# The first norm's weight and bias on the transposed rows, a new chunk order, two split last slots, two output banks

### What is the reference?

```python
mix_out = jnp.einsum("btd,de->bte", merged, w_out[l])
h = layer_norm(ALPHA * h + mix_out, ln1_g[l], ln1_b[l])
...
# peer_retrieve: per token 8 heads, each the best 16 of 128 x 128 keys
q = jnp.einsum("nd,de->ne", h, w_q).reshape(N, PEER_HEADS, 2, PEER_HALF)
s = jnp.einsum("nhpd,hpkd->nhpk", q, sub_keys)
sv, si = lax.top_k(s, PEER_TOPK)
comb = (sv[:, :, 0, :, None] + sv[:, :, 1, None, :]).reshape(N, PEER_HEADS, PEER_TOPK * PEER_TOPK)
cv, ci = lax.top_k(comb, PEER_TOPK)
...
# peer_experts: u and v are gathered rows, wc the softmax of the chosen sums
z = jax.nn.gelu(jnp.einsum("cd,ced->ce", hc, u))
ffn = jnp.einsum("ce,ced->cd", wc * z, v)
...
h = layer_norm(ALPHA * h + ffn, ln2_g[l], ln2_b[l])
```

### Which lines change?

The first norm now gives only the normalised rows (`xn`). They are transposed, and the weight and the bias are applied while the transposed rows are copied out of PSUM, in chunks of 64 columns, by ScalarE and VectorE. For that, weight and bias are brought into columns by eight small products behind the output product, and ScalarE copies these columns (`lncol`) out. The untransposed rows (`h1`) are made afterwards. Output product and query product take their chunks in the order 0, 1, 4, 5, 2, 3, 6, 7. The copy of the joined statistics and the step that adds epsilon go; epsilon comes in as the bias of the square root. The first index is written ahead of the sums of pairs. The last two slots are gathered as `u`, `u`, `v`, `v`. The weighted `v` goes to two banks of 256 columns, whose statistics are taken apart, and the output is stored in four parts. The warming products of TensorE change from (16, 8, 16, 3, 8) to (16, 0, 10, 8).

The diff, without the declarations of tiles and semaphores:

```diff
@@ -78,7 +78,11 @@
-WARM = (16, 8, 16, 3, 8)
+WARM = (16, 0, 10, 8)
+
+SPLIT_SLOTS = 2
+
+ROW_ORDER = (0, 1, 4, 5, 2, 3, 6, 7)
@@ -93,7 +97,8 @@
           + [("yb", k) for k in range(POOL_GROUPS)] + [("ya", k) for k in range(C)]
-          + [(f"q{n}", k) for n in range(len(PIECES)) for k in range(len(PIECES[n]) * C // 2)])
+          + [(f"q{n}", k // (2 // len(PIECES[n]))) for n in range(len(PIECES))
+             for k in ROW_ORDER if k % (2 // len(PIECES[n])) == 0])
 POS = {name: i for i, name in enumerate(STREAM)}
@@ -292,8 +301,12 @@
         MGT_BANK, PST_BANK, H1T_BANK = (0, 1), (1, 2), (2, 0)
-        Q_BANK, QT_BANK, S_BANK, F_BANK = (3, 0, 2), (4, 1, 3), (5, 6, 4), 7
+        Q_BANK, QT_BANK, S_BANK, F_BANK = (3, 0, 2), (4, 1, 3), (5, 6, 4), (7, 1)
+        LNCOL_BANK = 6
         QUARTERS = HD // 2
+
+        def ln1_column(i, k):
+            return lncol[:, i, k % (C // 2), k // (C // 2):k // (C // 2) + 1]
@@ -351,11 +364,13 @@
             stream(STREAM[POS[("xp", 0)]:])
-            sp.wait_ge(out_ready, 2)
-            for half in range(2):
-                sp.dma_start(out_d[:, half * HD:(half + 1) * HD], final[half * OWN:(half + 1) * OWN, :])\
-                    .then_inc(out_stored, 16)
-            sp.wait_ge(out_stored, 32)
+            for part in range(2):
+                sp.wait_ge(out_ready, part + 1)
+                for half in range(2):
+                    at = part * QUARTERS
+                    sp.dma_start(out_d[:, half * HD + at:half * HD + at + QUARTERS],
+                                 final[half * OWN:(half + 1) * OWN, at:at + QUARTERS]).then_inc(out_stored, 16)
+            sp.wait_ge(out_stored, 64)
@@ -372,7 +387,7 @@
-            pool.wait_ge(h1_ready, 2)
+            pool.wait_ge(h1_ready, 1)
             for copy in range(2):
@@ -385,17 +400,17 @@
                     pool.wait_ge(v_used, j - BUFS + 1)
-                if j < SLOTS - 1:
+                if j < SLOTS - SPLIT_SLOTS:
                     G.indirect_dma_start(uv[:, j % BUFS, :], None, uv_d,
...
                         .then_inc(uv_in[j % BUFS], 16)
-                else:
-
-                    rows = uv_d.rearrange("e (h d) -> (e h) d", h=2)
-                    for half, arrived in enumerate((uv_in[j % BUFS], last_v_in)):
-                        G.indirect_dma_start(uv[:, j % BUFS, half * D:(half + 1) * D], None, rows,
-                                             bass.IndirectOffsetOnAxis(ap=last_idx[:, half:half + 1], axis=0))\
-                            .then_inc(arrived, 16)
+            rows = uv_d.rearrange("e (h d) -> (e h) d", h=2)
+            for half in range(2):
+                for i in range(SPLIT_SLOTS):
+                    slot = (SLOTS - SPLIT_SLOTS + i) % BUFS
+                    G.indirect_dma_start(uv[:, slot, half * D:(half + 1) * D], None, rows,
+                                         bass.IndirectOffsetOnAxis(ap=last_idx[:, half, i:i + 1], axis=0))\
+                        .then_inc(last_v_in[i] if half else uv_in[slot], 16)
@@ -590,35 +605,44 @@
             pe.wait_ge(mgt_act, 1)
-            pe.wait_ge(mgt_dve, 1)
             pe.wait_ge(wo_in, 16 * C)
             merged_rows = chunk_of(mgt)
-            for k in range(C):
-                last = halves(O_BANK, merged_rows(k), wo[:, k, :], False, k == C - 1)
+            for k in ROW_ORDER:
+                if k == C // 4:
+                    pe.wait_ge(mgt_dve, 1)
+                last = halves(O_BANK, merged_rows(k), wo[:, k, :], False, k == ROW_ORDER[-1])
             last.then_inc(o_done, 1)
+
+            pe.wait_ge(lnh_in, 32)
+            for i in range(2):
+                for j in range(HD // P):
+                    last = mm(ps[:, LNCOL_BANK, (i * HD // P + j) * 2:(i * HD // P + j + 1) * 2],
+                              lnh[:, 0, i, j * P:(j + 1) * P], ident[:, 0:P:OWN], start=True, stop=True)
+            last.then_inc(lncol_done, 1)
             keep_warm(WARM[1], S_BANK[0])
...
             keep_warm(WARM[2], S_BANK[0])
-            square_transposes(H1T_BANK, h1, h1t_done, ready=h1_ready)
-            keep_warm(WARM[3], S_BANK[0])
-            pe.wait_ge(h1t_act, 1)
-            pe.wait_ge(h1t_dve, 1)
+            square_transposes(H1T_BANK, xn, h1t_done, ready=xn_ready)
             h1_rows = chunk_of(h1t)
...
                 width, at = HEAD_COLS * len(rounds), HEAD_COLS * rounds[0]
-                for k in range(C):
+                for k in ROW_ORDER:
                     per = 2 // len(rounds)
+                    if n == 0:
+                        copy = k % (C // 4) + 2 * (k >= C // 2) + 1
+                        pe.wait_ge(h1t_act if k in ROW_ORDER[:C // 2] else h1t_dve, copy)
                     name = (f"q{n}", k // per)
...
                         last = mm(ps[half * OWN:(half + 1) * OWN, Q_BANK[n], 0:width], h1_rows(k),
-                                  ring[:, ring_slot(name), col:col + width], start=k == 0, stop=k == C - 1)
+                                  ring[:, ring_slot(name), col:col + width], start=k == ROW_ORDER[0],
+                                  stop=k == ROW_ORDER[-1])
                     if k % per == per - 1:
@@ -635,14 +659,24 @@
-            mm(ps[:, F_BANK, :], alpha_ident[:, :], h1[:, :], start=True, stop=False)
+            pe.wait_ge(h1_ready, 1)
+            for part, bank in enumerate(F_BANK):
+                mm(ps[:, bank, 0:QUARTERS], alpha_ident[:, :], h1[:, part * QUARTERS:(part + 1) * QUARTERS],
+                   start=True, stop=False)
             for j in range(SLOTS):
                 pe.wait_ge(diag_ready, j + 1)
-                if j == SLOTS - 1:
-                    pe.wait_ge(last_v_in, 16)
-                halves(F_BANK, diag[:, j % 2, :], uv[:, j % BUFS, D:2 * D], False, j == SLOTS - 1).then_inc(v_used, 1)
+                if j >= SLOTS - SPLIT_SLOTS:
+                    pe.wait_ge(last_v_in[j - SLOTS + SPLIT_SLOTS], 16)
+                for part, bank in enumerate(F_BANK):
+                    for half in range(2):
+                        at = D + half * HD + part * QUARTERS
+                        last = mm(ps[half * OWN:(half + 1) * OWN, bank, 0:QUARTERS], diag[:, j % 2, :],
+                                  uv[:, j % BUFS, at:at + QUARTERS], start=False, stop=j == SLOTS - 1)
+                    if part == 0 and j == SLOTS - 1:
+                        last.then_inc(first_done, 1)
+                last.then_inc(v_used, 1)
                 if SLOTS - 9 < j < SLOTS - 3:
-                    keep_warm(WARM[4], X_BANK[0])
+                    keep_warm(WARM[3], X_BANK[0])
             pe.wait_ge(pst_ready, 2)
@@ -856,11 +890,17 @@
                 act.wait_ge(nvar_ready, n + 1)
-                S_.activation(nstat[:, n, 7:8], nstat[:, n, 6:7], ACT.Sqrt).then_inc(nsd_ready, 1)
-
+                S_.activation(nstat[:, n, 7:8], nstat[:, n, 6:7], ACT.Sqrt, bias=eps[:, 0:1]).then_inc(nsd_ready, 1)
+
+            act.wait_ge(lncol_done, 1)
+            S_.activation(lncol.rearrange("p i j h -> p (i j h)"), ps[:, LNCOL_BANK, 0:2 * C], ACT.Copy).then_inc(lncol_ready, 1)
             half_deviation(0)
             act.wait_ge(h1t_done, 1)
-            S_.activation(h1t[:, 0:QUARTERS], ps[:, H1T_BANK[0], 0:QUARTERS], ACT.Copy).then_inc(h1t_act, 1)
+            act.wait_ge(lncol_ready, 1)
+            for k in ROW_ORDER[:C // 2]:
+                at = k % (C // 2) * P + k // (C // 2) * OWN
+                S_.activation(h1t[:, at:at + OWN], ps[:, H1T_BANK[0], at:at + OWN], ACT.Identity,
+                              bias=ln1_column(1, k), scale=ln1_column(0, k)).then_inc(h1t_act, 1)
             for n, rounds in enumerate(PIECES):
@@ -1101,36 +1142,44 @@
-            def half_norm(n, row, bank, ready):
+            def whole_stats(n):
                 st = nstat[:, n, :]
-                ch.done(V.bn_stats(stats[:, n, 0:6], ps[:, bank, :]))
-                ch.wait()
-                V.bn_aggr(st[:, 0:2], stats[:, n, 0:6]).then_inc(pst_ready, 1)
+                ch.wait()
+                V.bn_aggr(st[:, 0:2], stats[:, n, 0:6 * (n + 1)]).then_inc(pst_ready, 1)
                 dve.wait_ge(pst_done, n + 1)
-                ch.done(V.tensor_copy(st[:, 2:4], ps[:, PST_BANK[n], 0:2]))
-                ch.wait()
-                ch.done(V.tensor_tensor(st[:, 4:5], st[:, 0:1], st[:, 2:3], ALU.subtract))
-                ch.done(V.tensor_scalar(st[:, 5:6], st[:, 3:4], EPS, None, ALU.add))
-                ch.wait()
-                V.scalar_tensor_tensor(st[:, 6:7], st[:, 4:5], st[:, 4:5], st[:, 5:6], ALU.mult, ALU.add)\
+                ch.done(V.tensor_tensor(st[:, 4:5], st[:, 0:1], ps[:, PST_BANK[n], 0:1], ALU.subtract))
+                ch.wait()
+                V.scalar_tensor_tensor(st[:, 6:7], st[:, 4:5], st[:, 4:5], ps[:, PST_BANK[n], 1:2], ALU.mult, ALU.add)\
                     .then_inc(nvar_ready, 1)
-                dve.wait_ge(lnh_in, 32)
-                ch.done(V.scalar_tensor_tensor(row, ps[:, bank, :], st[:, 2:3], lnh[:, n, 0, :],
```

(104 more changed lines are left out.)

### What did one profiled run look like?

One profiled execution on the slowest core, in us unless ns is written; L12 is line 12 of the kernel. 1 busy time (PEld: TensorE's weight loads), 2 busy tenths in 40 slices (PEclk: granted clock), 3 DMA queues, 4 the chain that ended last, 5 costly groups with the idle time before them and its releaser, 6 DMA issues.

```text
span 371.6 us, 4054 instructions; the slowest of 8 cores (368.4 to 371.6 us)
## 1 busy us (share of the span) xinstructions
PE 265.8 (72%) x1387; PEld 138.4 (37%) x1387; DVE 241.5 (65%) x602; ACT 115.0 (31%) x246; POOL 83.7 (23%) x84
## 2 busy tenths in 40 slices
PE   3879999999998979884617566274664356666862
PEld 3456899895986435532002000010000110000420
DVE  3898989486787653365697444994447964454354
ACT  1638438649789810004211000310001210000001
POOL 0000000000041000270605334135433163443200
PEclk9989999999999999999657655566555585555697
DMA  6999999955989999989999999999999999999961
GB/s 185 321 345 311 334 331 302 276 202 149 316 235 302 303 295 352 290 276 311 343 342 341 343 341 338 339 344 315 339 343 342 337 340 332 346 345 339 317 245 28
DMA packets 22453, 112.75 MB, mean 303 GB/s; under 512 B 2960, under 2 KB 3216, under 8 KB 14112
## 3 DMA queue, kind: packets, MB, share of 16 engines
q0 software_dynamic: 11008, 73.93, 59.5%
q1 hardware_dynamic: 11136, 38.45, 32.2%
q10 hardware_dynamic: 288, 0.11, 0.2%
HBM read 111.70 MB, written 0.26 MB: 301 GB/s over the span
## 4 chain that ended last, share of the span: by engine, by line
PE 36%; DMA 36%; DVE 15%; issue 7%; ACT 3%; POOL 1%; SPq 0%; DVEq 0%
DMA uv<-uv_d,idx 34%; PE ps L412 13%; PE ps L405 6%; PE ps L407 6%; PE ps L406 6%; DMA htok<-xs_d 2%; PE ps L441 2%; DVE M L1043 1%; POOL uv L389 1%; PE ps L620 1%; PE ps L537 1%; DVE X L1041 1%; DVE diag L1245 1%; ACT A L758 1%; DVE eq L1147 1%
## 5 line engine op out<-in xcount | busy, mean ns | idle before, releaser
L412 PE MATMUL ps<-uv,diag 128*64 128x512 f32 x256 | 104.5, 929 | 82.5 <-DVE diag L1245 81.6
L1238 DVE CUSTOM_DVE_ANT_0 junk<-h1dup,uv 128x1024 f32<-128x1024 f32 x64 | 78.4, 1225 | 68.9 <-DMA uv<-uv_d,idx 68.6
L389 POOL DMA_INDIRECT uv<-uv_d,idx x63 | 73.6, 1168 | 118.4 <-PE ps L412 106.0
L412 PEld LDWEIGHTS ps<-uv,diag 128*64 128x64 f32 x256 | 18.6, 185 | 163.8 <-DVE diag L1245 158.5
L881 ACT ACTIVATE gz<-z 128x1 f32<-128x1 f32 x64 | 13.0, 203 | 151.3 <-DVE z L1238 151.3
L405 PE MATMUL ps<-ht_hi,whi 128*128 128x256 f32 (+1 forms) x128 | 37.8, 295 | 1.6 <-DVE ht_lo L920 1.6
L407 PE MATMUL ps<-ht_hi,wlo 128*128 128x256 f32 (+1 forms) x128 | 37.2, 291 | 0.0
L406 PE MATMUL ps<-ht_lo,whi 128*128 128x256 f32 (+1 forms) x128 | 37.0, 289 | 0.0
L366 POOL DMA_DIRECT2D wo<-wo_d x8 | 4.4, 584 | 103.5 <-PE ps L407 103.5
L405 PEld LDWEIGHTS ps<-ht_hi,whi 128*128 128x128 f32 x128 | 24.9, 194 | 4.9 <-DVE ht_lo L920 2.4
L406 PEld LDWEIGHTS ps<-ht_lo,whi 128*128 128x128 f32 x128 | 24.9, 195 | 0.0
(11 more groups left out here) (177 smaller groups left out, 358.7 us busy)
## 6 DMA issues: line engine op xcount, KB each, us to landing
ring<-wgl_d SPq DMA_DIRECT2D x16, 512.0 KB, 16.8
ring<-wq_d SPq DMA_DIRECT2D x16, 512.0 KB, 20.6
ring<-wrnn_d SPq DMA_DIRECT2D x12, 512.0 KB, 15.7
ring<-wgr_d SPq DMA_DIRECT2D x8, 512.0 KB, 15.7
ring<-wpa_d SPq DMA_DIRECT2D x8, 512.0 KB, 9.7
wo<-wo_d POOLq DMA_DIRECT2D x8, 512.0 KB, 11.7
ring<-wxp_d SPq DMA_DIRECT2D x4, 512.0 KB, 13.7
ring<-wpb_d SPq DMA_DIRECT2D x4, 512.0 KB, 5.0
```

The lines of the kernel that those rows point to most:

```text
L389: G.indirect_dma_start(uv[:, j % BUFS, :], None, uv_d, bass.IndirectOffsetOnAxis(ap=idx[:, j:j + 1], axis=0))\
L412: last = mm(ps[half * OWN:(half + 1) * OWN, bank, :], stationary, tile[:, half * HD:(half + 1) * HD], start=start, stop=stop)
L1238: V.tensor_tensor_reduce(junk[:, :], h1dup[:, :], uv[:, j % BUFS, 0:D], 1.0, 0.0, ALU.mult, ALU.add, z[:, j:j + 1]).then_inc(z_ready, 1)
```

### How fast was the old version?

| what | value |
|---|---|
| time, median of 3 runs | 374.37 us (373.82 to 374.91) |
| profiled execution, its own time | 373.42 us |
| its span, the slowest of 8 cores | 371.6 us (368.4 to 371.6) |
| busy: TensorE, VectorE, ScalarE, GpSimd | 72%, 65%, 31%, 23% of the span |
| data moved, mean over the span | 112.75 MB, 303 GB/s |
| VectorE's half of the merged rows out of PSUM | 136.49 us, 0.42 us long |
| first index written | 156.48 us |
| statistics of the second norm | 364.58 us, 0.70 us long |

### What was predicted before the run?

Two stretches could move the end: output product to first gather, and last gathered bytes to store; between them gathers run at about 340 GB/s. Sum: 374.37 - 0.35 - 1.7 - 0.35 = about 371.9 us, range 370.4 to 373.3.

### Did it help?

New time over old: 1.0055, so slower.

The changed kernel takes 376.42 us in the median against 374.37 us for the kernel before: a ratio of 1.0055 (95% interval 1.0037 to 1.0073), so it is slower by about 2 us. The profiled execution took 377.15 us, and the span of its slowest core is 375.3 us. (The medians are of all runs; the ratio leaves out those in which some cores ran several per cent longer.)

A forecast was written before the change was run, and what follows sets the result against it.

The forecast's parts named there:

- The front gains nothing up to the query product: Output product to query product: column products and late table load eat the gains; query product at about 149.0 us, change 0.
- The query product keeps its length: First query product, before the first gather: the forecast priced only its start, about 149.0 us, with no term for its length.
- The first index leaves 0.35 us earlier: Retrieval before the first gather: the index, formed before the pair sums, leaves 0.35 us earlier.
- The tail gains 1.7 us from `u u v v`: After the last gathers: both u halves ahead of both v halves, last product at 361.7 instead of 363.45, 1.7 us saved.
- Statistics on two halves save 0.35 us: Tail, behind the last product: statistics on two halves save 0.35 of 0.70 us.
- The store: End of the tail: the path from last gathered bytes to the store could move the end; the sum had no store term.
- The way to the other side: Front 1.5 us dearer by late table load and 16 records, u halves no earlier: 375.6 us; chance of slower 0.04.

### Why was the prediction wrong?

It forecast 371.9 us (its terms add up to 371.97), a gain of 2.4 us; the kernel became about 2 us slower, with a ratio of 1.0055 (1.0037 to 1.0073), and on another chip 1.0042 (1.0016 to 1.0068). The main cause is that the first query product, on the path to the first gather, now runs in part at half of TensorE's clock: 4.92 us in the mean of the cores where it took 3.71, and 4.36 to 5.10 in three other traces with the same front. Of the stages that grew on both chips it grew most, apart from the stream of gathers on the first chip. With it come a store in four parts (0.58 us more) and a stream of gathers longer by 1.33 us on the first chip and 0.47 on the second, and they meet a tail that gave half of what was forecast.

- **The front gains nothing up to the query product: right within 0.22 us.** The prediction said that the eight column products (1.8 to 2.4 us for their 16 records) and the table load, pushed behind the copy of the columns, would eat what the earlier output product and the one-pass norm give. The products took 1.95 us. The square root came 1.67 us behind the pair product instead of 1.10. From ScalarE's merged rows to the start of the query product it was 13.15 us against 12.93. With the columns copied by VectorE the table load left the path and the square root came 0.84 us behind the pair product. (The Trainium skill, "ScalarE: Activation LUTs", section "What ACT_TABLE_LOAD costs", gives about 1283 ns for the load, which the trace's 1.28 us bears out, and about 1380 ns of drain on top, which it doesn't: the load starts 0.01 us after the copy ahead of it ends, and the square root 0.02 us after the load.)
- **The query product keeps its length: wrong, and the costliest step.** The sum carried it over unpriced. Its clock fell from 1.00 to 0.50. The runs showed two parts to the reason. The eight column products can bring the clock down without any gap: put alone into the kernel before, they did so on two of eight cores with TensorE busy throughout. With the late square root, the gap of about 1.3 us and only 10 warming products, it fell on 26 of 32 cores, on 11 of them ahead of the gap and on 15 within it or just behind it, and on 25 it reached the query product. The gap without the column products was not run. With 19 warming products the clock still fell on four of eight cores, but before the query product, which took 3.72 us on every core; that kernel measured 1.0004 (0.9967 to 1.0040). Merely leaving the eight replaced warming products out of the kernel before changed nothing (0.9997, clock 1.00 on all cores).
- **The first index leaves 0.35 us earlier: half right.** Gather 0 did leave earlier against the scores, by 0.27 us (the row that the forecast points at, the sums of pairs, is 0.22 us long). But with the sums behind the index each retrieval is longer by about 0.25 us, and gathers 1 to 7 come 0.5 us later against gather 0. The stretch from gather 0 to slot 61, held at no change in the forecast, grew by 1.33 us on one chip and 0.47 on another. With the order put back it was 0.5 to 1.35 us shorter than in three variants on the same chip, but over nine traces the lengths with either order overlap (200.86 to 201.98 us and 201.38 to 202.32). So the longer retrieval is shown, and that it lengthens the whole stream is not.
- **The tail gains 1.7 us from `u u v v`: mechanism right, size wrong.** The forecast took the last product from the dot products, with both `u` halves ahead of both `v` halves. The last weights were indeed ready 5.50 us behind slot 61's dot product instead of 7.13, close to the 1.7 us that it counted on. But the last product needs the last `v` too. The DMA engines' last bytes, read in slices of 0.23 us, came 5.77 us behind slot 61 in the mean, and 5.74 in the kernel before (on the second chip 5.74, and 5.34 before). The product started at 6.33 instead of 7.18, which is 0.85 us. On every core of the changed kernel it started 0.4 to 0.6 us behind the last bytes, where in the kernel before it was 1.0 to 2.4 us. The step that failed is that only the dot products were looked at, not the landing of the last bytes.
- **Statistics on two halves save 0.35 us: nearly right.** From the start of the last product to the end of the statistics it was 1.56 us instead of 1.83: 0.27 us. The last pass gave 0.16 back.
- **The store: left out of the sum.** Four parts of 64 KB instead of two of 128 KB made the stretch from the last pass to the end 3.91 us instead of 3.33, though the first two leave earlier: SyncE issues them one behind the other, 2.38 us for four against 1.15 for two. The halved parts landed 2.1 us after issue and the whole ones 2.3, in the median on the slowest core, so halving bought next to nothing. With two parts again it was 3.36.
- **The way to the other side** was named as a front 1.5 us dearer, and `u` halves that land no earlier, to 375.6 us. The front was indeed dearer by 1.16 us on the first chip and 0.62 on the second, but mostly by the clock, as the query product alone grew by 1.21 and 0.65 us; the `u` halves did land earlier. The time went beyond this figure, too, and a slower kernel had been given a chance of 0.04.

With the columns on VectorE, 14 warming products, the old order of the sums and a store in two parts, the kernel measured 0.9968 (0.9943 to 0.9993), against 1.0042 (1.0016 to 1.0068) for the whole change on that chip: 2.4 us less. These parts together carry the loss, and what is left of the change is a small gain. That the front alone matters is shown by the kernel with only the columns moved to VectorE: its front was 1.6 us shorter than that of a kernel with one split slot and the changed front, its tail 0.3 us shorter, and it measured 0.9988 (0.9959 to 1.0016) against 1.0043 (1.0027 to 1.0058) on the same chip. Open stays how the 2 us divide between clock, table load, stream and store: the stream's own length differs from trace to trace by more than its share.

### What carries over to other kernels?

When a change puts other work in the place of warming products, or lets TensorE wait longer, price the next matmul stage at both clock levels, and read the granted clock on all cores: here one core kept 3.72 us where another took 5.94. An instruction that moves an automatic table load (here a copy ahead of the square root) can put most of its 1.28 us on the path, 0.83 here; see what the engine does last before the load. At the end of a stream of gathers, ask first when the last bytes land: reordering them helps only down to that time.

### What was not expected of the hardware?

- The granted clock fell from 1.00 to 0.50 with TensorE busy 2.00 of every 2.00 us, behind 16 records of products with 2 columns each. It fell on 40 of 64 cores with those products and on none of 24 without them.
- An idle stretch of 1.1 us in the place of eight warming products left the clock at 1.00 on all eight cores.
- The same kernel's gathers take different times on different chips: 197.96 us from gather 0 to slot 61's dot product on one, 201.85 on another; the medians of this kernel are 374.37 us on the first chip and 377.6 to 377.8 on three others.
